# Moving the division of the attention probabilities from VectorE to ScalarE in a hybrid decoder block

## The chip, the core and the metric

The kernel runs on one core of a Trainium2 chip. Five engines run their own instruction queues, in order, and wait for each other by semaphores: TensorE (PE, matrix products; PEld is its weight load), VectorE (DVE), ScalarE (ACT), GpSimd (POOL) and SyncE (SP), which issues the DMAs. The metric is the device time of one execution in microseconds (us), lower is better.

## What is computed

A decoder block on 1024 tokens of width 1024, all in float32: one input projection, a gated short convolution and a sliding-window attention side by side, a shared output projection, a layer norm, a dense SwiGLU FFN and a second layer norm. The part that matters here is the attention: 16 query heads in 4 groups of 4 (one key and value head each), 8 blocks of 128 queries, each against the 256 keys of its own block and the one before (the first block has only its own 128).

```python
scores = jnp.where(valid[None, :, None, None], scores + bias, NEG_INF)
sink = sinks.astype(jnp.float32).reshape(N_KV_HEADS, GQA_GROUP)[:, :, None, None]
m = jnp.maximum(jnp.max(scores, axis=-1, keepdims=True), sink)
p = jnp.exp(scores - m)
probs = p / (jnp.sum(p, axis=-1, keepdims=True) + jnp.exp(sink - m))
out = jnp.einsum('bnkgqs,bnskd->bnqkgd', probs.astype(v.dtype), vb)
```

## The kernel before

Every large float32 product is made of three products of parts with fewer bits (high times high, low times high, high times low), 128x512 at a time, so each operand is written twice: its high part, mostly by ScalarE, and the rest, by VectorE or GpSimd. After a stage of convolution pairs (to about 350 us of the profile) comes the stage of the change: the remaining units of the input projection, 24 products of 128x512 each, with the attention woven between them. There are 32 attention blocks b = 8k + n, for key/value head k = 0..3 and query block n = 0..7. Heads 0 to 2 give a block 8 steps of three products on PE, head 3 gives it 12. The out projection, the FFN and the second norm follow.

What one block does, in the order of its data:

- PE makes the scores of 4 query heads (`scores`, L2005 and L2006), DVE scales them and adds the bias into `sc` (L1512) and reduces them to `neg_m` (L1516).
- ACT makes four exponentials, one per head, with the bias from `neg_m` and the row sums in `rsum` (`exponents`, L1060).
- DVE takes the reciprocal of the sums (`rden`, L1521) and multiplies all 128x1024 values in place (L1523): `normalise`.
- PE turns the probabilities in 128x128 tiles (`turn_probs`, L2016), 8 per block (4 where n = 0). ACT copies them as `pt_hi` (L1084), DVE subtracts for `pt_lo` (L1531).
- PE multiplies them by the values (`values`, L2029). ACT copies one half of the result (`o_lo`, L1090), DVE adds the halves (`o_sum`, L1542) and applies the attention gate (`tga`, L1545).

In between the engines serve the projection: ACT copies out the units (`q_st` L1043, gate `tga` L1048, `tgc` L1052), makes the high parts of weights (`w_hi`, L929), keys (`ks_hi`, L1070) and merged rows (`m_hi`, L1093), and DVE subtracts for `q_st` (L1490), `ks_lo` (L1461) and `m_lo` (L1454).

The order of all this is fixed by hand: `ACT_STEPS`, `DVE_STEPS`, `POOL_STEPS` and `PE_STEPS` give each step a place in counts of PE's steps, and each engine's queue is that list sorted. Nothing reorders at run time, so whatever waits holds all that stands behind it on its engine. DVE's steps of one block come 32 times with `SOFT` = 4 counts of the semaphore `soft_s`; PE waits for the fourth before it turns.

Of the kernel before, what the change touches and what calls it, by code (L numbers as in the profile page):

```python
# [22 lines left out]
ALU = mybir.AluOpType  # L23
ACT = mybir.ActivationFunctionType
AX_X = mybir.AxisListType.X

P = 128
# [6 lines left out]
G = NQ // NKV  # L34
NB = S // P
# [90 lines left out]
def block_at(b, later, later_of_short=None):  # L126
    k = b // NB
    return TURN_AT[k] + STEP[k] * (b % NB) + (later if STEP[k] == 12 else later_of_short or later)
# [6 lines left out]
def out_end(v):  # L135
    return OUT_FROM + 8 * (v + 1)
# [7 lines left out]
BLOCKS = range(NKV * NB)  # L144
# [4 lines left out]
def low_later(u):  # L149
# [11 lines left out]
    [(unit_end(last_unit(len(HEAD_TILES) - 2 + v)) + 0.2, "out_weight", v) for v in range(2)],  # L161
    [(out_end(v - 2) + 0.2, "out_weight", v) for v in range(2, DT)],
    [(block_at(b, 4.3, 3.6), "exp", b) for b in BLOCKS],
    [(block_at(b, 15.2, 9.5), "turn", b) for b in BLOCKS],
    [(block_at(b, 21.2, 16.15), "values", b) for b in BLOCKS],
    [(-30 if k == 0 else block_at(NB * k - 6, 8.1, 6.5), "keys", k) for k in range(NKV)],
# [48 lines left out]
STEPS_OF = 12  # L215


SOFT = 4


def turned(n, kb):
# [7 lines left out]
def build(nc, x, w_in, conv_w, sinks, w_out, ln1_g, ln1_b, w_gate, w_up, w_down, ln2_g, ln2_b, out):  # L229
    ctx = ExitStack()  # L230
    with ctx:  # L231
        def sem(name):
            return ctx.enter_context(nc.semaphore(name))

        def sb(stack, name, shape, dt=F32):
            return stack.enter_context(nc.sbuf_tensor(name, shape, dt))
# [42 lines left out]
        with ExitStack() as st:  # L279
# [23 lines left out]
            rden = sb(st, "rden", [P, G])  # L303
# [54 lines left out]
        def keys_of(k):  # L358
            return (ks_hi, ks_lo) if k % 2 else (ks_hi_even, ks_lo_even)
# [4 lines left out]
        prob = exps[:, 0:G * 2 * P].rearrange("p (g k) -> p g k", g=G)  # L364

        def prob_and_sink(g, lo):

            return exps[:, g * 2 * P + lo:(g + 1) * 2 * P + 1]
# [10 lines left out]
        w_first_s = sem("first_w_upper_depth_done")  # L379
        unit_s = sem("unit_done")  # L380
        x_kept, x_sum0 = sem("x_second_half_kept"), sem("x_first_half_sum")
        xf_s, xf_hi_s, xf_lo_s = sem("x_form"), sem("x_form_hi"), sem("x_form_lo")
        c_in = [sem(f"conv_block_landed{i}") for i in range(4)]
        c_sum_s, c_ph, c_pl, c_prod = sem("conv_w_sum"), sem("conv_w_hi"), sem("conv_w_lo"), sem("conv_product")
# [6 lines left out]
        scores_s, soft_s, exp_s = sem("scores_done"), sem("softmax_step"), sem("exp_done")  # L391
# [531 lines left out]
        def _(act):  # L923
            def high_part(landed, slot, free, count, raw_slot=None):
                raw_slot = slot if raw_slot is None else raw_slot
                act.wait_ge(w_in_s[raw_slot], landed)
                if free is not None:
                    act.wait_ge(free, count)
                act.activation(w_hi[:, slot], raw[:, raw_slot], ACT.Copy).then_inc(w_hi_s, 1)  # L929
# [94 lines left out]
            def head_weight(t):  # L1024

                if t < 2:
                    free, count = c_prod, max(n + 1 for n in range(7 * NCP) if n % 4 // 2 == head_slot(t))
                else:
                    free, count = unit_s, 2 * PRO_TILES + last_unit(before_in_slot(t)) + 1
                high_part(16 * ((PRO_TILES + t) // 2 + 1), head_slot(t), free, count, t % 2)  # L1030

            def head_unit(u):

                tile, h = UNITS[u]
                k, kind, j = HEAD_TILES[tile]
                bank = bank_of(head_bank(u))
                act.wait_ge(unit_s, 2 * PRO_TILES + u + 1)
                if kind == "q":
                    if k:
                        act.wait_ge(scores_s, NB * (k - 1) + 4 * (h + 1))  # L1040
                    for e in range(2):
                        rows = slice(e * HD, (e + 1) * HD)
                        act.activation(tokens(q_st[rows, 2 * j + e, half(h)]), bank[rows],  # L1043
                                       ACT.Copy).then_inc(q_hi_s, 1)
                elif kind == "ga":
                    if k:
                        act.wait_ge(merge_s, 2 * (k - 1) + h + 1)
                    act.activation(tokens(tga[:, j, half(h)]), bank, ACT.Tanh, scale=0.5).then_inc(ga_s, 1)  # L1048
                else:
                    if PLAIN.index(k):  # L1050
                        act.wait_ge(conv_s, 4 * (PLAIN.index(k) - 1) + h + 1)
                    act.activation(tokens(tgc[:, half(h)]), bank, ACT.Tanh, scale=0.5).then_inc(gc_s, 1)  # L1052

            def exponents(b):
                lo = P if b % NB == 0 else 0
                act.wait_ge(soft_s, SOFT * b + 2)
                for g in range(G):
                    if g:
                        act.wait_ge(exp_s, G * b + g)
                    act.activation(prob_and_sink(g, lo), sc[:, g, lo:], ACT.Exp, bias=neg_m[:, g:g + 1], scale=-1.0,  # L1060
                                   accum_out=rsum[:, g:g + 1]).then_inc(exp_s, 1)

            def keys_high(k):
                if k == 0:
                    act.wait_ge(k_copied, 4)
                if k > 1:
                    act.wait_ge(scores_s, NB * (k - 1))
                rows = slice((k % 2) * HD, (k % 2 + 1) * HD)
                for to in range(2):
                    act.activation(keys_of(k)[0][to * HD:(to + 1) * HD], kst[rows, k // 2], ACT.Copy).then_inc(prep_act, 1)  # L1070
# [57 lines left out]
            for step, n in ACT_STEPS:  # L1128
                if step == "unit":
                    head_unit(n)  # L1130
                elif step == "weight":
                    head_weight(n)
                elif step == "out_weight":
                    if n < 2:
                        high_part(16 * ((IN_TILES + n) // 2 + 1), n, unit_s,
                                  2 * PRO_TILES + last_unit(len(HEAD_TILES) - 2 + n) + 1)
                    else:
                        out_high_part(n)
                elif step == "exp":
                    exponents(n)  # L1140
                elif step == "turn":
                    probs_high(n)
                elif step == "values":
                    values_low(n)
                elif step == "keys":
                    keys_high(n)
                elif step == "value_rows":
                    value_rows_high(n)
                elif step == "mix_first":
                    if n in (0, 6):  # L1150
                        act.wait_ge(merge_s, 2 * (NKV - 1) + (n == 6))
                    if n == 0:
                        act.wait_ge(prep_dve, 8 * NKV)
                    mixer_high(0, n)
                else:
                    if n == 0:
                        act.wait_ge(scores_s, NKV * NB)
                    if n == 6:
                        act.wait_ge(merge_s, 2 * NKV)
                    mixer_high(1, n)  # L1160
# [168 lines left out]
        def _(dve):  # L1329
# [134 lines left out]
            def fill_bias(k, g):  # L1464

                if k > 1:
                    dve.wait_ge(soft_s, SOFT * NB * (k - 1))
                slope = float(np.float32(2.0 ** (-8.0 * (G * k + g + 1) / NQ)))
# [34 lines left out]
            def soft_done(b, step):  # L1503
                dve.wait_ge(soft_s, SOFT * b + step)

# [12 lines left out]
            def normalise(b):  # L1518
                lo = P if b % NB == 0 else 0
                dve.wait_ge(exp_s, G * (b + 1))  # L1520
                dve.reciprocal(rden[:], rsum[:]).then_inc(soft_s, 1)  # L1521
                soft_done(b, 3)
                dve.tensor_tensor(prob[:, :, lo:], prob[:, :, lo:],  # L1523
                                  rden[:].rearrange("p (g o) -> p g o", o=1).broadcast_to([P, G, 2 * P - lo]),
                                  ALU.mult).then_inc(soft_s, 1)

            def probs_low(b):
                k, n = b // NB, b % NB
# [312 lines left out]
            n = NB - 1  # L1841
# [11 lines left out]
        def _(pe):  # L1853
# [138 lines left out]
            def scores(b):  # L1992
# [6 lines left out]
                if b:  # L1999
                    pe.wait_ge(soft_s, SOFT * (b - 1) + 1)  # L2000
                keys = slice(max(n - 1, 0) * P, (n + 1) * P)
# [6 lines left out]

            def turn_probs(b):
                k, n = b // NB, b % NB  # L2010
                pe.wait_ge(soft_s, SOFT * b + SOFT)
                if b:
                    pe.wait_ge(pt_lo_s, k * NTURN + turned(n, 1 if n == 0 else 0))
                for kb in range(1 if n == 0 else 0, 2):
                    for g in range(G):
                        last = pe.transpose(ps[:, TURN + kb, blk(g)], prob[:, g, blk(kb)], ident[:])  # L2016
                    last.then_inc(turn_s, 1)
# [67 lines left out]
            def project_out(h, v, at={}):  # L2085
# [5 lines left out]
                else:  # L2091
                    pe.wait_ge(soft_s, SOFT * (NKV * NB - 1) + 1)
                bank = ps[:, out_bank(v), :]
# [145 lines left out]
```

## Time and profile before

| | us |
|---|---|
| median of 3 runs | 1345.29 |
| lowest, highest | 1345.0, 1345.65 |
| the profiled execution's own time | 1345.14 |
| its span (first to last instruction) | 1343.3 |
| granted TensorE clock | 0.999 |

| engine | busy us | share of the span |
|---|---|---|
| PE | 1329.7 | 99% |
| PEld | 1166.1 | 87% |
| DVE | 850.8 | 63% |
| ACT | 535.8 | 40% |
| POOL | 749.9 | 56% |

The first table says how long an execution takes; 1.8 us of it lie outside the span. The second is the mean over all stages. It hides that DVE is 90% or more busy in slices 12 to 16 of 40, which is the attention stage (about 358 to 626 us), where ACT is 60 to 70% busy. TensorE is granted its full clock in every slice.

### The profile page before, as it was taken

To read this page: it belongs to the slowest core of one execution; us is meant where nothing else is said; L and a number is where in the kernel's file an instruction comes from. 1 tells how busy PE (TensorE), PEld (TensorE's weight loads), DVE (VectorE), ACT (ScalarE), POOL (GpSimd) and SP (SyncE) were. 2 spreads that over 40 slices of the span, in tenths; PEclk is the share of its full clock that TensorE was granted. 3 is DMA by queue.
4 is the path that set the end of the run, shared out by engine and by line. 5 is a ranking of instruction groups with operands and counts; after the bars stand their busy time and mean duration, and the time that the engine had idled before them with its cause. 6 is when DMAs were issued, how large, how long until landed. Compare 5 with 4: busy or idle time off the path is not lost. (4 is left out here: it accounts for less than half of the span.)

```text
span 1343.3 us, 18094 instructions
## 1 busy us (share of the span) xinstructions
PE 1329.7 (99%) x6470; PEld 1166.1 (87%) x6470; DVE 850.8 (63%) x1169; ACT 535.8 (40%) x991; POOL 749.9 (56%) x514
## 2 busy tenths in 40 slices
PE   9999999999999999999999999999999999999997
PEld 8888888888888888888888888888888888888886
DVE  5655555555699999777688564544645455464547
ACT  6432232333476777655454332132322323223133
POOL 5588887786122222226880875483755737566374
PEclk9999999999999999999999999999999999999999
DMA  8311122211111111123620211221112112121113
GB/s 251 122 52 53 57 64 63 63 56 56 48 32 32 32 32 32 48 94 109 184 68 1 81 61 55 64 69 33 62 47 70 55 39 70 47 70 49 46 55 126
DMA packets 133298, 88.98 MB, mean 66 GB/s; under 512 B 9201, under 2 KB 123889, under 8 KB 133233
## 3 DMA queue, kind: packets, MB, share of 16 engines
q1 hardware_dynamic: 133232, 88.12, 21.6%
q8 instruction: 39, 0.64, 0.2%
q14 instruction: 27, 0.21, 0.1%
HBM read 79.72 MB, written 8.39 MB: 66 GB/s over the span
## 5 line engine op out<-in xcount | busy, mean ns | idle before, releaser
L869 POOL TENSOR_TENSOR w_lo<-raw,w_hi 128x512 fp32r<-128x512 f32 x80 | 110.4, 1381 | 203.4 <-ACT w_hi L1244 203.4
L712 POOL TENSOR_TENSOR w_lo<-raw,w_hi 128x1024 fp32r<-128x1024 f32 x22 | 53.4, 2429 | 162.0 <-ACT w_hi L929 152.8
L1702 DVE TENSOR_TENSOR res<-res,ps 128x512 f32<-128x512 f32 x128 | 87.1, 686 | 59.9 <-PE ps L1873 59.9
L1871 PE MATMUL ps<-hid_hi,wd_hi 128*128 128x512 f32 x320 | 121.5, 380 | 0.1
L1872 PE MATMUL ps<-hid_lo,wd_hi 128*128 128x512 f32 x320 | 121.3, 379 | 0.0
L1873 PE MATMUL ps<-hid_hi,wd_lo 128*128 128x512 f32 x320 | 121.3, 379 | 0.0
L2169 PE MATMUL ps<-act_hi,w_hi 128*128 128x512 f32 x320 | 121.3, 379 | 0.0
L2170 PE MATMUL ps<-act_lo,w_hi 128*128 128x512 f32 x320 | 121.3, 379 | 0.0
L2171 PE MATMUL ps<-act_hi,w_lo 128*128 128x512 f32 x320 | 121.3, 379 | 0.0
L744 POOL TENSOR_TENSOR w_lo<-raw,w_hi 128x512 fp32r<-128x512 f32 x60 | 83.4, 1391 | 42.1 <-ACT w_hi L964 42.0
L1983 PE MATMUL ps<-x_hi,w_hi 128*128 128x512 f32 x240 | 91.0, 379 | 0.0
L1984 PE MATMUL ps<-x_lo,w_hi 128*128 128x512 f32 x240 | 91.0, 379 | 0.0
L1985 PE MATMUL ps<-x_hi,w_lo 128*128 128x512 f32 x240 | 91.0, 379 | 0.0
L2169 PE MATMUL ps<-a_hi,w_hi 128*128 128x512 f32 x240 | 91.0, 379 | 0.0
L2170 PE MATMUL ps<-a_lo,w_hi 128*128 128x512 f32 x240 | 91.0, 379 | 0.0
L2171 PE MATMUL ps<-a_hi,w_lo 128*128 128x512 f32 x240 | 91.0, 379 | 0.0
L1871 PE MATMUL ps<-act_hi,w_hi 128*128 128x512 f32 x224 | 86.6, 386 | 0.0
L869 POOL TENSOR_TENSOR w_lo<-w_sum,w_hi 128x512 fp32r<-128x512 f32 x60 | 80.8, 1355 | 8.5 <-ACT w_hi L1244 8.3
L1872 PE MATMUL ps<-act_lo,w_hi 128*128 128x512 f32 x224 | 84.9, 379 | 0.0
L1873 PE MATMUL ps<-act_hi,w_lo 128*128 128x512 f32 x224 | 84.9, 379 | 0.0
L1244 ACT ACTIVATE w_hi<-raw 128x512 fp32r<-128x512 f32 x80 | 49.8, 622 | 70.8 <-POOL raw L881 50.6
L1060 ACT ACTIVATE exps<-sc,neg_m 128x257 f32<-128x257 f32 (+1 forms) x128 | 63.8, 498 | 23.9 <-DVE neg_m L1516 20.5
(261 smaller groups left out, 3627.5 us busy)
## 6 DMA issues: line engine op xcount, KB each, us to landing
raw<-in_w_in SPq DMA_DIRECT2D x60, 256.0 KB, 3.0
raw<-in_w_in SPq DMA_DIRECT2D x22, 512.0 KB, 3.8
raw<-in_w_gate SPq DMA_DIRECT2D x40, 256.0 KB, 2.9
raw<-in_w_up SPq DMA_DIRECT2D x40, 256.0 KB, 3.1
raw_d<-in_w_down SPq DMA_DIRECT2D x20, 512.0 KB, 3.3
raw<-in_w_out SPq DMA_DIRECT2D x16, 512.0 KB, 3.7
xs<-in_x SPq DMA_DIRECT2D x8, 512.0 KB, 7.3
x_channels<-res SPq DMA_DIRECT2D x2, 2048.0 KB, 7.8
```

What stands on the lines that cost most here:

```text
L744: pool.tensor_tensor(wide(ring(w_lo, n)), src, fp(wide(ring(w_hi, n))), ALU.subtract).then_inc(c_pl, 1)
L869: pool.tensor_tensor(wide(ring(w_lo, n)), src, fp(wide(ring(w_hi, n))), ALU.subtract).then_inc(pl_s, 1)
L1702: dve.tensor_tensor(tile, tile, bank, ALU.add).then_inc(add_s, 1)
L1871: pe.matmul(bank, w_h(t), hi, start=(t == 0), stop=False)
L1872: pe.matmul(bank, w_h(t), lo, start=False, stop=False)
L1873: last = pe.matmul(bank, w_l(t), hi, start=False, stop=(t == tiles - 1))
L1983: pe.matmul(out, hi, b_hi, start=(t == 0 and not on), stop=False, skip_group_check=True)
L1984: pe.matmul(out, hi, b_lo, start=False, stop=False, skip_group_check=True)
L1985: last = pe.matmul(out, lo, b_hi, start=False, stop=(t == 3), skip_group_check=True)
L2169: pe.matmul(out, hi, b_hi, start=(t == 0 and not on), stop=False, skip_group_check=True)
L2170: pe.matmul(out, hi, b_lo, start=False, stop=False, skip_group_check=True)
L2171: last = pe.matmul(out, lo, b_hi, start=False, stop=(t == 3), skip_group_check=True)
```

## The change

The multiplication by the reciprocals leaves DVE. DVE's `normalise` makes the reciprocals only, and a new ACT step, `divide`, makes four copies in place per block, one per query head, each with its head's column of `rden` as scale (128x256 each, 128x128 where n = 0). PE's turn waits for a new semaphore, `share_s`, which the copies raise. `SOFT` becomes 3. The new step has its own place in ACT's list; it stands right behind the block's exponentials, or, in head 3, a little later.

```diff
+    [(block_at(b, 8.4, 6.4), "divide", b) for b in BLOCKS],
...
-SOFT = 4
+SOFT = 3
...
+        share_s = sem("softmax_divided_on_act")
...
+            def divide(b):
+
+                lo = P if b % NB == 0 else 0
+                act.wait_ge(soft_s, SOFT * b + 3)
+                for g in range(G):
+                    act.activation(prob[:, g, lo:], prob[:, g, lo:], ACT.Copy,
+                                   scale=rden[:, g:g + 1]).then_inc(share_s, 1)
...
             def normalise(b):
                 lo = P if b % NB == 0 else 0
                 dve.wait_ge(exp_s, G * (b + 1))
+                if b:
+                    dve.wait_ge(share_s, G * b)
                 dve.reciprocal(rden[:], rsum[:]).then_inc(soft_s, 1)
-                soft_done(b, 3)
-                dve.tensor_tensor(prob[:, :, lo:], prob[:, :, lo:],
-                                  rden[:].rearrange("p (g o) -> p g o", o=1).broadcast_to([P, G, 2 * P - lo]),
-                                  ALU.mult).then_inc(soft_s, 1)
...
             def turn_probs(b):
                 k, n = b // NB, b % NB
-                pe.wait_ge(soft_s, SOFT * b + SOFT)
+                pe.wait_ge(share_s, G * (b + 1))
```

ACT's queue from the exponentials of block 2 (head 0) to those of block 3. `ks_hi` are the keys of the next head, `tga` the gate unit, `o_lo` the values of block 1, `w_hi` a weight tile, `pt_hi` the turned probabilities of block 2. Before:

```order
L1060 ACTIVATE exps,rsum<-sc,neg_m 128x257 [waits exp_done] x3
L1070 ACTIVATE ks_hi<-kst 64x1024 x2
L1048 ACTIVATE tga<-ps 128x512 [waits unit_done]
L1090 ACTIVATE o_lo<-ps 64x512 [waits o_step,values_done]
L929 ACTIVATE w_hi<-raw 128x1024 [waits unit_done,w_landed0]
L1084 ACTIVATE pt_hi<-ps 128x512 [waits probs_turned] x2
L1060 ACTIVATE exps,rsum<-sc,neg_m 128x257 [waits softmax_step]
```

Now, at the same place:

```order
L1062 ACTIVATE exps,rsum<-sc,neg_m 128x257 [waits exp_done] x3
L1070 ACTIVATE exps<-exps,rden 128x256 [waits softmax_step]
L1070 ACTIVATE exps<-exps,rden 128x256 x3
L1080 ACTIVATE ks_hi<-kst 64x1024 x2
L1050 ACTIVATE tga<-ps 128x512 [waits unit_done]
L1100 ACTIVATE o_lo<-ps 64x512 [waits o_step,values_done]
L931 ACTIVATE w_hi<-raw 128x1024 [waits unit_done,w_landed0]
L1094 ACTIVATE pt_hi<-ps 128x512 [waits probs_turned] x2
L1062 ACTIVATE exps,rsum<-sc,neg_m 128x257 [waits softmax_step]
```

Four copies that wait for DVE's reciprocal have come between the exponentials and all that stood behind them.

DVE's queue in head 3, from the reciprocal of block 25 to the low parts of its turned probabilities; `sc` and `neg_m` are those of block 26, `o_sum` and `tga` those of block 24, `m_lo` rows of the merged product. Before:

```order
L1521 RECIPROCAL rden<-rsum 128x4 [waits exp_done]
L1523 TENSOR_TENSOR exps<-exps,rden 128x1024 [waits softmax_step]
L1542 TENSOR_TENSOR o_sum<-ps,o_lo 64x256 [waits o_step,o_lo_copied]
L1542 TENSOR_TENSOR o_sum<-ps,o_lo 64x256
L1545 SCALAR_TENSOR_TENSOR tga<-tga,o_sum 128x2x128 [waits ga_tanh_done,o_step]
L1454 SCALAR_TENSOR_TENSOR m_lo<-res,m_hi 128x512 [waits m_hi_done]
L1512 SCALAR_TENSOR_TENSOR sc<-ps,bias 128x4x256 [waits softmax_step,head_prep_dve,scores_done]
L1516 TENSOR_REDUCE neg_m<-sc 128x4 [waits softmax_step]
L1454 SCALAR_TENSOR_TENSOR m_lo<-res,m_hi 128x512 [waits m_hi_done]
L1531 TENSOR_TENSOR pt_lo<-ps,pt_hi 128x512 [waits pt_hi_done] x2
```

Now:

```order
L1535 RECIPROCAL rden<-rsum 128x4 [waits softmax_divided_on_act,exp_done]
L1552 TENSOR_TENSOR o_sum<-ps,o_lo 64x256 [waits o_step,o_lo_copied]
L1552 TENSOR_TENSOR o_sum<-ps,o_lo 64x256
L1555 SCALAR_TENSOR_TENSOR tga<-tga,o_sum 128x2x128 [waits ga_tanh_done,o_step]
L1466 SCALAR_TENSOR_TENSOR m_lo<-res,m_hi 128x512 [waits m_hi_done]
L1524 SCALAR_TENSOR_TENSOR sc<-ps,bias 128x4x256 [waits softmax_step,head_prep_dve,scores_done]
L1528 TENSOR_REDUCE neg_m<-sc 128x4 [waits softmax_step]
L1466 SCALAR_TENSOR_TENSOR m_lo<-res,m_hi 128x512 [waits m_hi_done]
L1541 TENSOR_TENSOR pt_lo<-ps,pt_hi 128x512 [waits pt_hi_done] x2
```

The multiplication has left DVE's row, and `o_sum`, which waits for a copy of ACT, follows the reciprocal directly. On ACT that copy, `o_lo` of block 24, stands in both orders next to block 25's softmax. Before:

```order
L1060 ACTIVATE exps,rsum<-sc,neg_m 128x257 [waits exp_done] x3
L1093 ACTIVATE m_hi<-res 128x512
L1090 ACTIVATE o_lo<-ps 64x512 [waits o_step,values_done]
```

Now:

```order
L1070 ACTIVATE exps<-exps,rden 128x256 x3
L1100 ACTIVATE o_lo<-ps 64x512 [waits o_step,values_done]
L1103 ACTIVATE m_hi<-res 128x512
```

The copy `o_lo` stood one row behind the exponentials and now stands behind the division.

## Rows read from the trace of the kernel before

**Rows 1.** The page: busy us, share of the span, instructions.

```profile
PE 1329.7 (99%) x6470; PEld 1166.1 (87%) x6470; DVE 850.8 (63%) x1169; ACT 535.8 (40%) x991; POOL 749.9 (56%) x514
```

**Rows 2.** The waits, 350 to 640 us: total us, times, longest.

```profile
PEld ps L2029 <- DVE pt_lo L1531: 1.0, 3, 0.4
PE ps L2016 <- DVE exps L1523: 2.2, 6, 0.7
```

**Rows 3.** Windows, busy us of PE, PEld, DVE, ACT, POOL; clock, DMA.

```profile
400.00:420.00 20.00, 19.60 (x106) 17.07 (x105) 19.22 (x30) 14.41 (x37) 4.75 (x2) 1.00 0.13 38
```

**Rows 4.** Groups: count, busy us, mean ns of one, idle before.

```profile
L1523 DVE TENSOR_TENSOR exps<-exps,rden 128x1024 f32<-128x1024 f32 x28 | 37.2, 1327 | 1.0
L1120 ACT ACTIVATE act_hi<-res,lnb 128x512 fp32r<-128x512 f32 x16 | 11.3, 723 | 16.4 <-DVE res L1583 16.3
```

**Rows 5.** Timeline (start, us, engine), head 0, blocks 2 and 3, ACT and DVE.

```profile
371.54 2.14 ACT L1070 ACTIVATE ks_hi<-kst 64x1024 fp32r<-64x1024 f32 x2
371.76 1.23 DVE L1523 TENSOR_TENSOR exps<-exps,rden 128x1024 f32<-128x1024 f32 x1
...
374.94 1.06 ACT L929 ACTIVATE w_hi<-raw 128x1024 fp32r<-128x1024 f32 x1
...
376.03 1.08 ACT L1084 ACTIVATE pt_hi<-ps 128x512 fp32r<-128x512 f32 x2
377.00 0.51 ACT L1060 ACTIVATE exps<-sc,neg_m 128x257 f32<-128x257 f32 x1
377.64 0.51 ACT L1060 ACTIVATE exps<-sc,neg_m 128x257 f32<-128x257 f32 x1
...
379.86 0.16 DVE L1521 RECIPROCAL rden<-rsum 128x4 f32<-128x4 f32 x1
380.06 1.23 DVE L1523 TENSOR_TENSOR exps<-exps,rden 128x1024 f32<-128x1024 f32 x1
```

**Rows 6.** Timeline, PE: the turns of blocks 2 and 3.

```profile
374.05 1.04 PE L2016 MATMUL ps<-ident,exps 128*128 128x128 f32 x8
...
381.70 1.04 PE L2016 MATMUL ps<-ident,exps 128*128 128x128 f32 x8
```

**Rows 7.** Timeline, head 0, blocks 6 and 7.

```profile
404.91 0.17 DVE L1521 RECIPROCAL rden<-rsum 128x4 f32<-128x4 f32 x1
405.00 1.21 ACT L1043 ACTIVATE q_st<-ps 64x512 fp32r<-64x512 f32 x2 [1.58 <-PE ps L2006]
...
413.39 1.23 DVE L1523 TENSOR_TENSOR exps<-exps,rden 128x1024 f32<-128x1024 f32 x1
...
414.04 0.38 PE L1859 MATMUL ps<-act_lo,w_hi 128*128 128x512 f32 x1
...
414.68 1.09 PE L2016 MATMUL ps<-ident,exps 128*128 128x128 f32 x8 [0.26 <-DVE exps L1523]
```

**Rows 8.** Timeline, PE: the turn of block 15, head 1.

```profile
478.28 1.09 PE L2016 MATMUL ps<-ident,exps 128*128 128x128 f32 x8 [0.26 <-DVE exps L1523]
```

**Rows 9.** Timeline, head 0, block 0.

```profile
358.15 0.69 DVE L1523 TENSOR_TENSOR exps<-exps,rden 128x512 f32<-128x512 f32 x1
...
358.96 0.60 PE L2016 MATMUL ps<-ident,exps 128*128 128x128 f32 x4
```

**Rows 10.** Timeline, head 3, blocks 25 and 26.

```profile
559.87 0.17 DVE L1521 RECIPROCAL rden<-rsum 128x4 f32<-128x4 f32 x1
...
561.21 0.86 DVE L1542 TENSOR_TENSOR o_sum<-ps,o_lo 64x256 f32<-64x256 f32 x2
...
566.04 1.28 DVE L1531 TENSOR_TENSOR pt_lo<-ps,pt_hi 128x512 fp32r<-128x512 f32 x2
...
568.14 0.38 PE L2029 MATMUL ps<-pt_hi,vs 128*128 128x512 f32 x1
...
576.69 1.28 DVE L1531 TENSOR_TENSOR pt_lo<-ps,pt_hi 128x512 fp32r<-128x512 f32 x2
...
578.61 0.38 PE L2029 MATMUL ps<-pt_hi,vs 128*128 128x512 f32 x1
```

More of the change, by code:

```diff
@@ L1140, in _ @@
                     exponents(n)
+                elif step == "divide":
+                    divide(n)
                 elif step == "turn":
```

## The prediction

> **What bounds the kernel now.** I read the page's engine shares first: PE is busy 1329.7 of 1343.3 us [rows 1], so an edit elsewhere can only give back what PE waits, or add to it. Next the waits of the attention stage: six times PE stands before the turn of the probabilities for DVE's multiplication, 2.2 us in all, and three times the weight load of the value product stands for `pt_lo`, 1.0 us [rows 2]. Then a window inside the stage: of 20 us DVE is busy 19.2 and ACT 14.4 [rows 3]. So DVE is nearly as full as PE there and ACT has room, about 5.6 us in 20. Last the timeline, since the queues are in order and a mean says nothing about which wait ends last.
>
> A wait costs PE more than its listed idle time. The product ahead of block 7's turn starts at 414.04 and the turn at 414.68 [rows 7]; such a product otherwise takes 0.215 us from start to start, so 0.42 is lost where 0.26 is listed. With 0.15 added to each, the six turns cost 2.2 + 6 x 0.15 = 3.1, and the three value products 3 x 0.4 = 1.2. All that the change can win is 4.3 us, 0.3% of the time.
>
> **What leaves DVE.** 28 multiplications of 1.33 us mean and 4 of half size [rows 4], 40 us. They hid under PE except for the 4.3 us above. DVE, lighter by 1.3 us a block, is no longer late with the reciprocal; I credit the whole 4.3 and charge below what takes its place.
>
> **What a copy costs on ACT.** The trace has no copy with a scale per partition. It has two instructions of ACT with such an operand: 128x512 with `lnb`, 723 ns [rows 4], and an exponential of 257 elements, 0.51 us [rows 5]. The difference is 0.83 ns an element and the fixed part 0.30, so a copy of 256 elements takes 0.51. Without the operand 128x1024 takes 1.06 [rows 5], a fixed part of 0.21, and by that two copies of 512 would take 0.63 each; two `pt_hi` copies take 1.08 together [rows 5], so neighbours overlap by at least 0.1: four copies take 3 x 0.42 + 0.51 = 1.77 us. Bounds: without the cost of the operand 3 x 0.31 + 0.41 = 1.34; without overlap, as the two `q_st` copies of 1.21 show [rows 7], 3 x 0.53 + 0.51 = 2.10. I take 1.77, since both nearest rows give it. The hand-over from the reciprocal's start to DVE's multiplication is 0.20 (379.86 to 380.06) [rows 5] and I take the same for ACT.
>
> The trace bears out the price that the Trainium skill states: in "ScalarE: Activation LUTs", under "What ACT_TABLE_LOAD costs", an activation with one per-partition operand takes about 280 ns plus 0.833 ns an element, and neighbours overlap by about 93 ns. The row has 723 ns where the page's formula makes 707. By the page four copies would take 1.68, 0.1 less a block, and my estimate of the sum by it would be about +1 us in place of what follows.
>
> **What the copies delay.** They stand right behind the exponentials, so `q_st` or `tga`, `o_lo`, `w_hi`, `pt_hi` and the next exponentials all stand behind them, and behind the reciprocal that they wait for. The common part of a block on ACT is hand-over 0.24, copies 1.79, `pt_hi` 0.98, exponentials 2.51 (pitch 0.64, 377.00 to 377.64 [rows 5]), together 5.5. A q block adds 1.24 + 0.5, a gate block 0.62 + 0.5, a weight 1.06, block 2 of a head the keys, 2.14. Over a head: 8 x 5.52, less 1.4 for the short first block, 7.0, 4.5, 4 x 1.06, 2.1 and 0.6 for value rows: 61.2. In q blocks DVE's subtraction for `q_st` stands ahead of the reciprocal and outlasts the exponentials by some 0.25, four times: 62.2. PE's pitch for a head is 478.28 - 414.68 = 63.6 [rows 7, 8], less about 1.6 of waits and their refill, 62.0. ACT's loop has become as long as PE's. It does not set the pace over a head, but a block that is over PE's 7.65 (374.05 to 381.70 [rows 6]) eats slack that is hardly rebuilt.
>
> - Block 2 to 3. The copies would run from 371.76 to 373.53, the keys, which before began at 371.54, end at 375.69 and not at 373.68 [rows 5], and all behind them is 2.0 later: exponentials done at 381.5, copies at 383.5. The turn stood at 381.70 [rows 6], so up to 1.8 is late. PE is 0.6 late itself by then (next item but one), and block 2's exponentials start earlier, as DVE makes `neg_m` earlier. I take 0.7 (0 to 1.2), in heads 0, 1 and 2: 2.1.
> - Block 6 to 7, with q and weight: from the reciprocal at 404.91 [rows 7] copies to 406.9, `q_st` 408.1, `o_lo` 408.6, `w_hi` 409.7, `pt_hi` 410.7, exponentials 413.2, copies 415.2, where the multiplication ended at 414.62 and PE arrived at about 414.4 [rows 7]. Between 0 (if the lighter DVE brings reciprocal 6 earlier by all of 1.3) and 0.8; I take 0.5, three times: 1.5.
> - Block 0: the multiplication of 0.69 ends at 358.84, the turn starts at 358.96 [rows 9]. Four copies of 128 elements, 0.40 at a pitch of 0.31, take 1.33: late by 0.64, less 0.1 of slack, and with the refill 0.6. The first blocks of heads 1 and 2 I put at 0.2 each (0 to 0.6): together 1.0.
> - Head 3. Here PE has 12 steps a block and its turns have room. But DVE's `o_sum` follows the reciprocal, and its source `o_lo` now stands behind the four copies. Before, `o_sum` started 1.34 after the reciprocal (559.87 to 561.21) [rows 10]; now 0.20 + 1.79 + 0.60 is 2.5 at least, 1.15 late. Everything behind it on DVE, `m_lo`, `sc`, `neg_m`, `pt_lo`, slides too. `pt_lo` ended at 567.32 and the values started at 568.14: slack 0.82; a block later 577.97 and 578.61: 0.64 [rows 10]. So 0.35 in block 25, and in block 26 another 1.15 on the 0.8 still carried, less 0.64: 1.3. With 0.25 for blocks 28 to 30: 1.9 (0.9 to 3.6).
>
> **The sum.** New: 2.1 + 1.5 + 1.0 + 1.9 = 6.5. Gone: 4.3. Net +2.2. The profiled execution took 1345.14 (span 1343.3 and 1.84 around it), so 1347.3; it lies 0.15 under the median of the runs, so 1347.5 there.
>
> **The rivals.** A difference of 0.2%, 2.7 us, is about what a measurement of this kernel can tell from none.
>
> - *ACT's loop becomes the bound* (slower). The place is heads 0 to 2, the price 8 x the excess of the copies per head. It decides from a copy pitch of about 0.45, since loop and pitch of a head are equal at 0.42. With copies of 2.10, 0.33 more a block, it is 24 x 0.33 = 8 us, with 0.3 x 3 in head 3 some +11, 1356. With 0.46, +5 to +6. For it: ACT's loop has no slack by my own count, and the `q_st` pair shows copies without overlap. Against: those write half the partitions, and 128-partition copies overlap in the rows.
> - *The relief wins* (faster). With 1.34 for the copies, 0.43 less a block, blocks 3 and 7 wait no more, block 0 waits 0.3 and head 3 its lower 0.9: 1.2 new against 4.3 gone, -3.1, 1342.3. It decides from a copy pitch of about 0.31. For it: DVE is the fuller engine by 4.8 us in 20 [rows 3]. Against: the operand's 0.1 us is in a row.
> - *An even exchange*: the earlier reciprocals carry blocks 3 and 7 wholly, and 0.35 is all that head 3 loses: new 2 to 4.3, between -2.3 and 0, about 1344.3.
> - *The change does not do what it says*: DVE gets freer, but its reciprocals wait just as long for `pt_hi` of the block before, and PE's six waits stay as they are with a new name: the sum +6.5, 1352. Block 7's walk above is near that; the others are not, as their multiplications were never late.
>
> **Chances.** The forecast, 0 to +2.7: 0.47, with 1347.5 in its upper part since three of four items were taken at their middle. Even exchange: 0.14. The loop as bound: 0.25. The waits renamed: 0.08. The relief wins: 0.06. The forecast's own range is 1345.3 to 1348. The range for 8 in 10 goes from 1344.0 to 1352.0; what is left out is most of the relief and the far end of the loop. Faster by over 0.2%: 0.06; within: 0.61; slower: 0.33.
>
> **What would show it.** In the waits of the changed kernel: PE before L2016 for ACT in blocks 0, 3 and 7 of heads 0 to 2, some 4.6 with refill, no wait for DVE there, and the wait for `pt_lo` in head 3 at blocks 25 and 26. The copies at 0.51 us, pitch 0.42. DVE's busy time lower by 40 us and ACT's higher by 28 x 1.8 + 4 x 1.3 = 55. ACT waiting for the reciprocal 0.2 in gate blocks and up to 1 in q blocks. The forecast is wrong if the copies' pitch is not 0.42, if blocks 4 to 6 wait too (the loop is then the bound), or if head 3's values do not wait.

## The result, and the profile after it

The changed kernel took 1353.77 us (median of four runs, 1352.74 to 1354.2), the kernel before it 1345.47 on the same chip (1345.0 to 1345.71). The ratio is 1.0062, with a 95% interval of 1.005 to 1.0074: slower by 8.3 us, where +2.2 was forecast and 1352.0 was the end of the range. The profiled execution took 1353.75, its span 1351.9, at a granted clock of 0.999.

The page of the changed kernel, busy us, share and instructions, against [rows 1]:

```profile
PE 1330.6 (98%) x6470; PEld 1166.1 (86%) x6470; DVE 826.2 (61%) x1137; ACT 584.9 (43%) x1119; POOL 748.7 (55%) x514
```

ACT has gained 49 us, near the forecast of 55. DVE has lost only 25 of the 40 us that left it: something on DVE has become longer. Its waits in the attention stage (total us, times, longest), against [rows 2]:

```profile
DVE o_sum L1552 <- ACT o_lo L1100: 23.7, 14, 2.9
ACT exps L1070 <- DVE rden L1535: 22.2, 29, 2.5
...
PE ps L2026 <- ACT exps L1070: 8.8, 9, 1.5
...
PE ps L2039 <- DVE pt_lo L1541: 1.6, 2, 0.9
```

PE waits 8.8 us before the turn where it waited 2.2, for ACT now; and ACT in its turn waits 22.2 us for the reciprocal. The window of [rows 3] shows the same:

```profile
400.00:420.00 20.00, 18.47 (x102) 16.26 (x101) 16.34 (x25) 17.07 (x40) 3.42 (x2) 1.00 0.09 27
```

Of 20 us neither ACT (17.07) nor DVE (16.34) is full, and PE is idle for 1.5. So no engine's total sets the pace; it is a chain across engines. To find it I grouped the stage's instructions by shape (count, busy us, mean ns, idle before). Three rows of the changed kernel:

```profile
L1070 ACT ACTIVATE exps<-exps,rden 128x256 f32<-128x256 f32 x112 | 47.8, 497 | 16.9 <-DVE rden L1535 16.9
L1555 DVE SCALAR_TENSOR_TENSOR tga<-tga,o_sum 128x256 f32<-128x256 f32 x32 | 34.0, 1061 | 1.1
L1070 ACT ACTIVATE exps<-exps,rden 128x128 f32<-128x128 f32 x16 | 5.1, 390 | 5.3 <-DVE rden L1535 5.3
```

and the row of the kernel before that answers to the second:

```profile
L1545 DVE SCALAR_TENSOR_TENSOR tga<-tga,o_sum 128x256 f32<-128x256 f32 x32 | 22.9, 715 | 1.1
```

The copies cost what was forecast. The gate `tga`, which the change does not touch, took 715 ns and takes 1061: 11 of the 15 us that DVE did not lose. The timeline of the changed kernel, blocks 6 and 7 of head 0, shows why (start, us, engine; what is repeated between is left out). It answers to [rows 7]:

```profile
404.31 0.17 DVE L1535 RECIPROCAL rden<-rsum 128x4 f32<-128x4 f32 x1
404.52 1.71 ACT L1070 ACTIVATE exps<-exps,rden 128x256 f32<-128x256 f32 x4 [0.45 <-DVE rden L1535]
...
407.35 0.59 ACT L1100 ACTIVATE o_lo<-ps 64x512 f32<-64x512 f32 x1
407.85 1.04 ACT L931 ACTIVATE w_hi<-raw 128x1024 fp32r<-128x1024 f32 x1
408.07 0.99 DVE L1552 TENSOR_TENSOR o_sum<-ps,o_lo 64x256 f32<-64x256 f32 x2
408.97 2.37 POOL L714 TENSOR_TENSOR w_lo<-raw,w_hi 128x1024 fp32r<-128x1024 f32 x1 [12.26 <-ACT w_hi L931]
409.10 2.53 DVE L1555 SCALAR_TENSOR_TENSOR tga<-tga,o_sum 128x256 f32<-128x256 f32 x1
...
411.55 1.27 DVE L1541 TENSOR_TENSOR pt_lo<-ps,pt_hi 128x512 fp32r<-128x512 f32 x2
...
412.85 1.41 DVE L1502 TENSOR_TENSOR q_st<-ps,q_st 64x512 fp32r<-64x512 f32 x2
...
414.29 0.18 DVE L1535 RECIPROCAL rden<-rsum 128x4 f32<-128x4 f32 x1
414.50 1.71 ACT L1070 ACTIVATE exps<-exps,rden 128x256 f32<-128x256 f32 x4 [2.11 <-DVE rden L1535]
...
416.26 1.09 PE L2026 MATMUL ps<-ident,exps 128*128 128x128 f32 x8 [1.53 <-ACT exps L1070]
```

Read it downwards. The copy `o_lo` stands behind the division and releases `o_sum` on DVE; `w_hi`, next in ACT's queue, releases `w_lo` on GpSimd. One takes 0.99, the other 1.04, so the gate and `w_lo` start 0.13 apart. GpSimd is first (408.97), and the gate, 0.43 us long elsewhere, ends at 411.63, which is 0.29 after GpSimd's end (408.97 + 2.37 = 411.34). All behind it on DVE is 2.1 us late: `pt_lo`, `q_st`, the reciprocal. ACT has finished its exponentials at 412.4 and waits 2.11; PE waits 1.53.

This meeting occurs ten times while heads 0 to 2 are served, the gate then taking 1.8 to 2.6 us. Before the change it was milder: in the same stretch six gates of 1.2 to 1.8 and three of 0.62. Its counterparts to the meeting above, and to the changed kernel's next one (418.95 and 418.98), are in the trace before:

```profile
407.85 2.37 POOL L712 TENSOR_TENSOR w_lo<-raw,w_hi 128x1024 fp32r<-128x1024 f32 x1 [11.21 <-ACT w_hi L929]
409.89 0.62 DVE L1545 SCALAR_TENSOR_TENSOR tga<-tga,o_sum 128x256 f32<-128x256 f32 x1
...
415.65 2.38 POOL L712 TENSOR_TENSOR w_lo<-raw,w_hi 128x1024 fp32r<-128x1024 f32 x1 [5.42 <-ACT w_hi L929]
417.13 1.18 DVE L1545 SCALAR_TENSOR_TENSOR tga<-tga,o_sum 128x256 f32<-128x256 f32 x1
```

There `o_sum` did not wait for `o_lo`, the gates came 2.04 and 1.5 later than `w_lo`, and met its last 0.3 and 0.9 only; they too end 0.29 and 0.28 after GpSimd (410.51, 410.22 and 418.31, 418.03). It cost little then, though not nothing: a gate of 0.62 stands ahead of each of the three waits of 0.26 at block 7, and the held multiplications of 2.15 (427.85 and 491.45) ended right before the turns at 430.05 and 493.66, which lost 0.2 each.

I then looked at each place where PE waits, how much later its next product starts than such a product otherwise does. What PE lost there, refill included: block 0 0.52; block 3 of the three heads 0.56, 0.44, 0.59; block 7 of each head 1.68; the first blocks of heads 1 and 2 1.55 each; the blocks from 24 on 2.2 in three pieces. Together 12.4.

### The profile page after: what moved, and what is told of

The parts are those of the page before. It is cut to its first block and busy times, and to the rows that moved or that the text cites. A ratio compares the mean times of both kernels' runs of the same rounds, so it can differ in the third digit from the quotient of the medians.

```text
span 1351.9 us, 18221 instructions
## 1 busy us (share of the span) xinstructions
PE 1330.6 (98%) x6470; PEld 1166.1 (86%) x6470; DVE 826.2 (61%) x1137; ACT 584.9 (43%) x1119; POOL 748.7 (55%) x514
## 5 line engine op out<-in xcount | busy, mean ns | idle before, releaser
L1881 PEld LDWEIGHTS ps<-hid_hi,wd_hi 128*128 128x128 f32 x320 | 60.5, 189 | 9.3 <-DVE res L1706 0.8
```

The source lines that it names most:

```text
L1881: pe.matmul(bank, w_h(t), hi, start=(t == 0), stop=False)
```

## The experiments

Three theories stood. *Collision*: DVE's gate is held while GpSimd's `w_lo` runs, and the change makes them start together. *Loop*: ACT's work per block has become as long as PE's, and the gate is a bystander. *Own order*: the reciprocal is late because `q_st`'s subtractions stand ahead of it.

**GpSimd waits for the gate.** On the changed kernel, for the 12 weight tiles of heads 0 to 2; `o_s` counts DVE's three steps `o_sum`, `o_sum`, `tga`, so `w_lo` starts behind the gate. ACT's queue is untouched.

```diff
                 if step == "weight":
+                    if 4 <= n <= 15:
+                        pool.wait_ge(o_s, 3 * (unit_end(last_unit(before_in_slot(n))) // 8 - 1))
                     low_part(PRO_TILES + n + 1, head_slot(n), n % 2)
```

> The changed kernel, but GpSimd starts each weight's low part (w_lo, 12 tiles of heads 0 to 2) only when VectorE has done the attention gate (tga) of the block that stands beside it. Collision theory: tga reads two SBUF tensors, starts 0.1 us after w_lo and lasts until w_lo is done (2.5 us in place of 0.43, eight times 1.8 to 2.6 in the changed kernel); pt_lo, q_st and the reciprocal behind it come 2.1 late, which makes the waits of 1.5 before the turns of blocks 7 and 8. Then tga is 0.43 everywhere, the waits of blocks 7, 8, 15, 16, 23 shrink from 1.4 to 1.5 to at most 0.5, and the time falls by 5 to 7, to 1347 to 1349. Rival, ScalarE's loop is the bound by its own length: the reciprocal's lateness costs little, the waits stay within 0.5 of what they are, and the time stays within 2 of 1353.8.

Measured 1343.55 (ratio to the kernel before 0.9987, interval 0.9977 to 0.9996): 10.2 less than the changed kernel. Its timeline at the same place, and its waits:

```profile
409.01 0.43 DVE L1557 SCALAR_TENSOR_TENSOR tga<-tga,o_sum 128x256 f32<-128x256 f32 x1
409.52 2.38 POOL L714 TENSOR_TENSOR w_lo<-raw,w_hi 128x1024 fp32r<-128x1024 f32 x1 [13.25 <-DVE tga L1557]
...
412.33 0.18 DVE L1537 RECIPROCAL rden<-rsum 128x4 f32<-128x4 f32 x1
412.54 1.71 ACT L1072 ACTIVATE exps<-exps,rden 128x256 f32<-128x256 f32 x4 [0.24 <-DVE rden L1537]
```

```profile
PE ps L2028 <- ACT exps L1072: 1.2, 3, 0.4
PE ps L2041 <- DVE pt_lo L1543: 0.6, 1, 0.6
```

The gate takes 0.43, the reciprocal comes 1.96 earlier, ACT waits 0.24 for it in place of 2.11, and block 7 waits no more. All four copies a block are still on ACT, and with them PE's listed waits come to 1.8 us. The time fell further than the 5 to 7 expected. The waits of blocks 7, 8, 15, 16 and 23 went wholly and not only down to 0.5, and gave 1.7 each from turn to turn, refill included; block 24 gave 1.2 and was not on the list.

**The reciprocal ahead of `q_st`.** On the changed kernel; the gate still meets `w_lo`.

```diff
     if kind == "q" and 0 < unit_end(u) <= LAST_TURN:
-        return 1.5 if (j, h) == (1, 0) else 5.5
+        return 1.5 if (j, h) == (1, 0) else 6.35
```

> The changed kernel, but VectorE's two subtractions for q_st (1.44 us together) stand behind the block's reciprocal, not ahead of it. If a late reciprocal makes the waits (by the collision or by q_st), ScalarE's copies of blocks 6 and 7 start up to 1.4 earlier, five waits of 1.5 shrink to some 0.3 and the time falls by about 6, to 1347 to 1349, though the collisions stay. If ScalarE's loop is long in itself, the time stays within 2 of 1353.8.

Measured 1349.04 (1.0027, 1.0018 to 1.0037): −4.7, just short of what was expected. The waits, and the gate that is still held:

```profile
PE ps L2026 <- ACT exps L1070: 3.3, 6, 1.3
PE ps L2039 <- DVE pt_lo L1541: 2.4, 3, 1.0
...
409.12 2.52 DVE L1555 SCALAR_TENSOR_TENSOR tga<-tga,o_sum 128x256 f32<-128x256 f32 x1
```

Taking 1.4 us out of DVE's queue ahead of the reciprocal gives back 4.7 of the 10.2: the order on DVE passes the delay on, but does not make it.

**Nobody divides.** On the kernel before; the multiplication is left out, so the probabilities stay undivided. It prices the relief alone.

```diff
-SOFT = 4
+SOFT = 3
...
-                soft_done(b, 3)
-                dve.tensor_tensor(prob[:, :, lo:], prob[:, :, lo:],
-                                  rden[:].rearrange("p (g o) -> p g o", o=1).broadcast_to([P, G, 2 * P - lo]),
-                                  ALU.mult).then_inc(soft_s, 1)
```

> The kernel before without the multiplication by the reciprocals; nobody divides, so this part of the computation is left out. It shows what VectorE's relief is worth alone. The prediction's term: 4.3 gone, 1341 to 1342, with no wait before the turns. If the lighter VectorE wins less (its reciprocal waits for something else), 1343 to 1345.

Measured 1339.63 (0.9959, 0.9945 to 0.9973): −5.5, below the 1341 to 1342 expected, and PE waits for nothing in the stage. Yet the gate has

```profile
L1541 DVE SCALAR_TENSOR_TENSOR tga<-tga,o_sum 128x256 f32<-128x256 f32 x32 | 33.5, 1046 | 1.1
```

almost the changed kernel's 1061. With DVE lighter the gate comes sooner, 0.5 to 0.95 behind `w_lo` in all 12 meetings of heads 0 to 2. So the collision comes with the missing multiplication already: between blocks 6 and 7 of head 0 the gate starts 2.04 behind `w_lo` in the kernel before, 0.51 here, and 0.13 in the changed kernel, where it waits for `o_lo` as well. It costs nothing as long as no copies stand between reciprocal and turn. It takes both: the gate held, and a chain behind it without slack.

**Copies without a scale.** On the changed kernel, the probabilities undivided again; the edit makes the four copies shorter.

```diff
-                    act.activation(prob[:, g, lo:], prob[:, g, lo:], ACT.Copy,
-                                   scale=rden[:, g:g + 1]).then_inc(share_s, 1)
+                    act.activation(prob[:, g, lo:], prob[:, g, lo:], ACT.Copy).then_inc(share_s, 1)
```

> The changed kernel with the same four copies in place, but without the scale, so the division is left out. A copy should take 0.40 in place of 0.50 and four of them 1.3 in place of 1.7. Loop theory: each block of the loop is 0.4 shorter, 24 blocks of heads 0 to 2 give up to 8 back, 1346 to 1348. Collision theory: only the nine waits shrink, by 0.4 each at most, 3 to 4 less, about 1350, and the waits of blocks 7 and 8 stay over 1.

Measured 1347.52 (1.0016, 1.0007 to 1.0026): −6.2. The timeline:

```profile
407.91 2.16 DVE L1554 SCALAR_TENSOR_TENSOR tga<-tga,o_sum 128x256 f32<-128x256 f32 x1
...
412.96 1.33 ACT L1070 ACTIVATE exps<-exps 128x256 f32<-128x256 f32 x4 [2.12 <-DVE rden L1534]
414.34 1.09 PE L2025 MATMUL ps<-ident,exps 128*128 128x128 f32 x8 [0.80 <-ACT exps L1070]
```

Four copies take 1.33 where they took 1.71 (414.50), and ACT waits just as long for the reciprocal, 2.12. The time lies inside the range expected by the loop theory (1346 to 1348) and not at the 1350 of the collision, and block 7's wait of 0.80 is under the 1 that the latter expected. Yet this experiment cannot tell the two apart, because the edit changes the collision too: at this place the gate starts 0.50 behind `w_lo` (407.41) where it started 0.13 behind, and takes 2.16 in place of 2.53. Both 0.38 of copy and 0.37 of gate are gone from the chain before that turn, and block 7 comes 0.73 closer to block 6. What decides between the theories is the first experiment and the one with quarters below, where the copies keep their length.

**The same wait on the kernel before** (the first diff, without the rest of the change):

> The kernel before (VectorE multiplies) with GpSimd's wait for the gate operation as in e1. In the kernel before tga was stretched six times or so, to 1.2 to 1.8 us, and two multiplications to 2.15. Collision theory: it costs before only where PE waits: some 1 to 2.5 less, 1343 to 1344.5. If e1's gain had come from something else that the later w_lo brings, for instance less DMA or power contention, this kernel would gain as much as e1 did, 8 to 10.

Measured 1344.96 (0.9999, 0.9989 to 1.0009): no change, where 1343 to 1344.5 was expected. PE's turn waits are 2.1 (3 times), and

```profile
L1525 DVE TENSOR_TENSOR exps<-exps,rden 128x1024 f32<-128x1024 f32 x28 | 39.9, 1425 | 1.0
```

against 1327 in [rows 4]: delayed, `w_lo` meets the multiplication, which is now held eight times and before was four times (2.1 in most). The same wait frees the gates here and holds multiplications instead, so it brings no gain of its own; that the first experiment's gain is the changed kernel's loss undone rests on this and on the quarters below, which leave the start of `w_lo` where it was.

**Both edits on the changed kernel** (GpSimd behind the gate, and the reciprocal ahead of `q_st`):

> The changed kernel with both edits, GpSimd behind the gate operation (e1) and the reciprocal ahead of q_st (e2). e1 left PE 1.2 us of waits before the turns and 0.6 for pt_lo. If the edits are independent, the turns' waits go and the time is 1 to 1.5 under e1, 1342. If the later q_st or pt_lo then makes PE wait, no better than e1.

Measured 1345.16 (0.9998, 0.9988 to 1.0008), 1.6 more than with the wait alone, where 1342 was expected if the edits were independent. Its turn waits are 3.0 in 4, the longest 1.3. From turn to turn the 1.6 lies in two places, the turns of blocks 11 and 19, which follow the one before 0.84 and 0.86 later than with the wait alone. Why moving the reciprocal hurts there once the collision is gone stays open.

**`w_lo` in quarters.** On the changed kernel, with `w_lo` released as before: GpSimd's instruction becomes four of 128x256. The first three raise a semaphore of GpSimd's own, and the fourth waits for it, so that `w_lo_s` still tells that all are done.

```diff
+        quarter_s, quarters = sem("w_lo_quarter"), [0]
...
-                pool.tensor_tensor(w_lo[:, slot], raw[:, slot if raw_slot is None else raw_slot], fp(w_hi[:, slot]),
-                                   ALU.subtract).then_inc(w_lo_s, 1)
+                src = slot if raw_slot is None else raw_slot
+                for c in range(4):
+                    if c == 3:
+                        pool.wait_ge(quarter_s, quarters[0])
+                    part = pool.tensor_tensor(w_lo[:, slot, 2 * c:2 * c + 2], raw[:, src, 2 * c:2 * c + 2],
+                                              fp(w_hi[:, slot, 2 * c:2 * c + 2]), ALU.subtract)
+                    part.then_inc(quarter_s if c < 3 else w_lo_s, 1)
+                    quarters[0] += c < 3
```

> The changed kernel with each w_lo of GpSimd made in four instructions of a quarter instead of one of 2.4 us; the work is the same and starts at the same time. If VectorE is held until the GpSimd instruction that runs is done, tga lasts at most a quarter's length more, about 1.1 us, and the time falls by 5 to 8. If the two share bandwidth as long as both have work, or GpSimd holds VectorE while it has any, tga stays at 2.5 and the time within 1.5 of 1353.8.

Measured 1344.08 (0.9992, 0.9982 to 1.0002): −9.7, more than the 5 to 8 expected.

```profile
408.75 3.10 POOL L719 TENSOR_TENSOR w_lo<-raw,w_hi 128x256 fp32r<-128x256 f32 x4 [12.61 <-ACT w_hi L938]
408.88 0.88 DVE L1562 SCALAR_TENSOR_TENSOR tga<-tga,o_sum 128x256 f32<-128x256 f32 x1
```

The gate still starts 0.13 behind GpSimd, and now takes 0.88 in place of 2.53: DVE is held until the GpSimd instruction that runs has ended, not until GpSimd is idle. With the first experiment this makes the cause shown twice: one edit moves `w_lo` away from the gate, the other leaves it there and cuts it, and neither touches ACT's or DVE's queue. The turn waits are again 1.2 (3 times).

**Both edits on the kernel before**, to see how good it could be made without the change:

> The kernel before with both edits of e6. Its multiplication is then ready 1.4 earlier in q blocks and PE's six waits before the turns go: 4 to 5 less than before, 1340.5 to 1341.5, at or below e6. If the multiplication is the load that matters, it stays above e6's time.

Measured 1350.45 (1.0038, 1.0023 to 1.0052), where 1340.5 to 1341.5 was expected: off by 9, and of the wrong sign. The multiplication now comes right behind the gate, that is into `w_lo`:

```profile
411.59 2.39 POOL L712 TENSOR_TENSOR w_lo<-raw,w_hi 128x1024 fp32r<-128x1024 f32 x1 [14.45 <-DVE tga L1547]
412.72 0.18 DVE L1523 RECIPROCAL rden<-rsum 128x4 f32<-128x4 f32 x1
412.94 2.12 DVE L1525 TENSOR_TENSOR exps<-exps,rden 128x1024 f32<-128x1024 f32 x1
```

```profile
L1525 DVE TENSOR_TENSOR exps<-exps,rden 128x1024 f32<-128x1024 f32 x28 | 45.3, 1618 | 1.0
```

Twelve of 28 take 2.1, and two of the four half-size ones 1.7. With the same two edits and the division on ACT the kernel took 1345.16, 5.3 less: in this order the division belongs on an engine that GpSimd does not hold.

**The division shared**: on the changed kernel ACT copies heads 0 and 1 of the group and DVE multiplies heads 2 and 3.

```diff
-SOFT = 3
+SOFT = 4
...
-                for g in range(G):
+                for g in range(2):
...
-                    dve.wait_ge(share_s, G * b)
+                    dve.wait_ge(share_s, 2 * b)
...
+                soft_done(b, 3)
+                dve.tensor_tensor(prob[:, 2:, lo:], prob[:, 2:, lo:],
+                                  rden[:, 2:].rearrange("p (g o) -> p g o", o=1).broadcast_to([P, 2, 2 * P - lo]),
+                                  ALU.mult).then_inc(soft_s, 1)
...
-                pe.wait_ge(share_s, G * (b + 1))
+                pe.wait_ge(share_s, 2 * (b + 1))
+                pe.wait_ge(soft_s, SOFT * b + SOFT)
```

Alone, then with GpSimd behind the gate, then with `w_lo` in quarters:

> The changed kernel with the division split: ScalarE scales heads 0 and 1 of each block by two copies, VectorE multiplies heads 2 and 3 in one operation of 128x512 (0.69 us), side by side. The turn could start 0.9 after the reciprocal in place of 1.8, and ScalarE's loop is 0.84 shorter, but nothing keeps GpSimd off the gate operation. Collision theory: some tga stay at 2.5 and make waits of up to 0.7, 1343 to 1347. If only the loop's length counts, 1340 to 1341.5.

> The split of e9 with GpSimd's wait of e1. e1 kept 1.8 us of waits and e3, with no division, stands at 1339.6; with half the copies all of e1's waits should go: 1340 to 1342, below both kernels. If VectorE's half multiplication, which also reads two SBUF tensors, now meets w_lo instead, it lasts up to 2.1 and the time is no better than 1343.5.

> The split of e9 with w_lo in quarters as in e7. No operation of VectorE is then held over 0.7 us wherever it falls: 1340 to 1342. If the more frequent collisions add up, 1343 to 1344.5.

Measured 1347.49 (1.0016, 1.0007 to 1.0026), half a microsecond above its range, then 1340.65 (0.9967, 0.9955 to 0.998) and 1340.5 (0.9963, 0.9949 to 0.9978), both as expected. The gates of the first, and of the second:

```profile
L1559 DVE SCALAR_TENSOR_TENSOR tga<-tga,o_sum 128x256 f32<-128x256 f32 x32 | 28.0, 874 | 1.1
```

```profile
L1561 DVE SCALAR_TENSOR_TENSOR tga<-tga,o_sum 128x256 f32<-128x256 f32 x32 | 14.3, 445 | 1.1
```

With the gate held, sharing leaves 3.5 us of turn waits (5 times); without, in both of the others, PE waits for nothing in the stage, and they are 1.0 and 0.9 from the kernel where nobody divides. The last has the lowest time, level with the second within the spread of the runs: 4.4 us (0.33%) below the kernel before in the same runs (1344.9), and 13 below the changed kernel.

## Why the prediction was wrong

Three steps lead from the kernel before to the changed one: −5.5 for the multiplication that leaves DVE (nobody divides), +3.9 for the copies on ACT (1343.55 − 1339.63, in which GpSimd's wait has also come in), +10.2 for the gates that are held (1353.77 − 1343.55). Each begins where the last one ends, so their sum, +8.6, is the whole difference by construction (+8.3 against the kernel before as it ran beside the changed one) and confirms nothing by itself. By the prediction's own steps:

- **"All that the change can win is 4.3."** Undersized: 5.5. Turn to turn the stage gives back 5.3: from the first turn (358.96, and 358.51 where nobody divides) to the last (624.76, and 619.00) it takes 265.8 before and 260.5 there. So about 1.0 is lost where no wait is listed, which the prediction's price of a listed wait does not reach. Another 0.45 lies ahead of the first turn, where the edit changes nothing yet.
- **"A copy of 256 elements takes 0.51, pitch 0.42."** Held: 497 ns, four in 1.71, a pitch of 0.40; the halves 390 ns. The unscaled bound of 1.34 held too, at 1.33.
- **"Block 2 to 3", 0.7 each.** Held nearly: 0.56, 0.44, 0.59. **Block 0**, 0.6: 0.52.
- **"Block 6 to 7", 0.5 each. This step failed**: 1.68, three times. Its walk has the reciprocal only as late as the exponentials and `q_st` make it, and gives DVE's gate its usual length. In the trace the reciprocal was 2.1 behind. The walk moved `o_lo` and `w_hi` on ACT by 0.5 and more, but did not follow what they release on two other engines: that `o_sum` would now wait for `o_lo` in these blocks, and that with this and with the lighter DVE gate and `w_lo` would start together.
- **"The first blocks of heads 1 and 2 at 0.2 each."** Failed with it: 1.55 each, behind a gate of 2.63 (418.98 in head 0). The five places were put at 1.9 and cost 8.1, 6.2 more. That this equals the miss of 6.1 is in part luck: the relief was 1.0 to 1.2 larger than forecast, and PE lost about as much again in the changed kernel where no wait is listed (13.6 from turn to turn, block 0's wait included, where the places above make 12.4).
- **Head 3**, 1.9: measured 2.2, near by luck, as more than half of it has another reason than the one given. `o_sum` followed the reciprocal at 2.56 (567.13 to 569.69), as "2.5 at least, 1.15 late" says (its three terms add up to 2.59), and block 26's values waited 0.64. The largest single wait was block 24's, behind a held gate at 551.20, which the prediction didn't have:

```profile
555.27 0.46 PE L2039 MATMUL ps<-pt_hi,vs_even 128*128 128x512 f32 x1 [0.95 <-DVE pt_lo L1541]
...
569.69 0.94 DVE L1552 TENSOR_TENSOR o_sum<-ps,o_lo 64x256 f32<-64x256 f32 x2 [2.39 <-ACT o_lo L1100]
...
576.21 0.45 PE L2039 MATMUL ps<-pt_hi,vs 128*128 128x512 f32 x1 [0.64 <-DVE pt_lo L1541]
```

- **The sum of the new costs**, 6.5, was too high for what it meant: with the collision taken out by GpSimd's wait the copies cost 3.9. Both terms erred against the change, by 1.2 and 2.6. With GpSimd's wait the change is 1.6 faster than the kernel before (1345.14 in the same runs), where the sum has it 2.2 slower. It loses by a term that was not in the sum.
- **The rivals.** The loop as bound has the measured time inside its 1350 to 1356, but not the mechanism: its own deciding point, a pitch of 0.45, was not reached (0.40), and with all copies on ACT two kernels run at 1343.6 and 1344.1. What it had right is that ACT's loop has no slack by the count: PE's unhindered head takes 62.0 (from turn to turn, nobody dividing), as the prediction has it, and ACT's count was 62.2. That is argued to be why the held gate shows nearly in full; where nobody divides it shows not at all. Nor were the waits merely renamed: there were nine, the longest 1.5, where there had been six of at most 0.7.

What stays open: why both edits together are 1.6 slower than the one, at blocks 11 and 19. And the runs tell the hold by its times alone; no row shows what inside the chip holds DVE.

## What to carry to other kernels

Whoever moves work between queues should list not only what the moved instructions delay, but who is released by each delayed instruction, on every engine: here a lighter DVE and one copy released late set two engines off together that had been 1.5 to 2 us apart. Before an instruction of VectorE with two operands in SBUF is costed at its usual length, look what GpSimd runs at that moment, and whether it is long; cutting the GpSimd instruction in four made the meeting cheap without any new order. And when a step falls between two engines that are both nearly full, try half of it on each.

## What the runs showed of the hardware

- A VectorE instruction with both operands in SBUF that starts while GpSimd runs a subtraction from SBUF is held until that instruction ends. The gate (0.43 alone) ends 0.28 to 0.29 after GpSimd's end whenever GpSimd is first, in every trace, whether it started 0.03 or 2.0 behind it; the 128x1024 multiplication (1.23 alone) 1.08 after it (415.06 against 413.98 above), the 128x512 one 0.55.
- Instructions of VectorE with one operand in PSUM are not held: `pt_lo` took 1.28 for its two in the kernel before with both edits, from 411.43, while `w_lo` ran from 411.59 to 413.98. This is how the Trainium skill has it in "SBUF — State Buffer", under "Who interferes with whom": an instruction of VectorE with two inputs from SBUF contends with one of GpSimd that reads SBUF, and one with at most one such input, outside the two-port modes, does not; the shared pair of ports is an exclusive lock, and the order of issue decides who blocks. The rows of these two points and of the next agree.
- The hold works both ways. While GpSimd is first it loses nothing: `w_lo` takes 2.37 to 2.39 with a held gate beside it or without. When VectorE is first, its instruction keeps its length and GpSimd's is longer, as in the changed kernel in head 0:

```profile
377.58 0.43 DVE L1555 SCALAR_TENSOR_TENSOR tga<-tga,o_sum 128x256 f32<-128x256 f32 x1
377.66 2.58 POOL L714 TENSOR_TENSOR w_lo<-raw,w_hi 128x1024 fp32r<-128x1024 f32 x1 [21.00 <-ACT w_hi L931]
```

In the stage, every `w_lo` of more than 2.45, up to 2.84, starts while such an instruction of VectorE (a gate, a multiplication, `m_lo`) runs, in all traces. In quarters `w_lo` takes 2.91 undisturbed, 0.5 more than in one piece, and 3.10 with a held gate, as the quarter that follows the gate takes 0.92 in place of 0.73.
- The copy with a scale per partition costs 0.09 more an instruction than the one without (497 against 405 ns), and four in a row 1.71 against 1.33.
